# Transfers ordered by first need, background casts from DRAM to DRAM, and another form of the squared ReLU

**Trace summary.** The page is one execution under the profiler, slowest core; times in us unless marked ns, Lnnn a source line. Parts: engine busy times, 40 slices in busy tenths (PEclk is TensorE's granted clock), DMA queues, the critical chain, the costliest instruction groups (busy, mean ns, idle before and its releaser), DMA issues.

```text
span 3532.8 us, 46835 instructions; the slowest of 8 cores (3516.7 to 3532.8 us)
## 1 busy us (share of the span) xinstructions
PE 3190.3 (90%) x16096; PEld 1452.2 (41%) x16096; DVE 1907.8 (54%) x2793; ACT 1204.1 (34%) x2325; POOL 1064.0 (30%) x677
## 2 busy tenths in 40 slices
PE   1896799877998989999998998999999898999998
PEld 0342344433443444444343444444444344444443
DVE  0563464652455467365554457657445557737453
ACT  0451141331432434142352433425142342514131
POOL 1232222432132144243233034434212224414222
PEclk9998899988999999999999999999999999999999
DMA  9768664867645433443534643343463634343442
GB/s 208 196 171 183 158 183 150 207 152 182 209 151 154 167 136 123 167 146 132 184 129 155 200 152 132 132 144 122 149 200 143 188 132 144 129 154 124 156 156 84
DMA packets 83991, 554.94 MB, mean 157 GB/s; under 512 B 9504, under 2 KB 9520, under 8 KB 22192
## 3 DMA queue, kind: packets, MB, share of 16 engines
q1 hardware_dynamic: 71856, 483.73, 38.6%
q0 software_dynamic: 11904, 68.22, 12.1%
HBM read 551.44 MB, written 68.68 MB: 176 GB/s over the span
## 4 chain that ended last, share of the span: by engine, by line
PE 73%; DVE 9%; issue 7%; DMA 5%; ACT 3%; another core or an unknown queue 2%; DVEq 0%; ACTq 0%; POOL 0%; POOLq 0%; SPq 0%
PE ps L601 27%; PE ps L983 21%; PE ps L608 10%; PE ps L1019 6%; DMA mring<-ws 4%; DVE hid L970 2%; DVE xnb L624 2%; PE ps L1026 1%; DMA wsb<-mring 1%; DVE bst L617 1%; PE ps L1020 1%; DVE h L660 1%; PE ps L896 1%; PE ps L918 1%
## 5 line engine op out<-in xcount | busy, mean ns | idle before, releaser
L601 PE MATMUL ps<-xT,mring 128*128 128x512 bf16 x4096 | 944.9, 384 | 44.0 <-DMA mring<-ws 15.8
L983 PE MATMUL ps<-mring,hid 128*128 128x512 bf16 x4096 | 910.5, 383 | 45.2 <-DMA mring<-ws 43.5
L970 DVE TENSOR_TENSOR hid<-tmpa 128x512 bf16<-128x512 f32 x396 | 479.9, 1225 | 291.8 <-ACT tmpa L969 278.3
L983 PEld LDWEIGHTS ps<-mring,hid 128*128 128x128 bf16 x4096 | 402.3, 99 | 533.9 <-issue 70.4
L601 PEld LDWEIGHTS ps<-xT,mring 128*128 128x128 bf16 x4096 | 394.0, 99 | 523.1 <-issue 97.7
L660 DVE SCALAR_TENSOR_TENSOR h<-h,ps 128x512 f32<-128x512 f32 x256 | 174.3, 682 | 710.4 <-PE ps L983 659.4
L969 ACT ACTIVATE tmpa<-ps 128x512 f32<-128x512 f32 x512 | 303.4, 596 | 608.7 <-PE ps L601 507.6
L654 POOL TENSOR_TENSOR h<-h,lnr_sb 128x1024 f32<-128x1024 f32 x128 | 320.6, 2513 | 514.9 <-ACT lnv L620 336.4
L608 PE MATMUL ps<-sring,xT 128*128 128x512 bf16 x2048 | 461.2, 381 | 6.9 <-DMA sring<-ws 5.8
L970 POOL TENSOR_TENSOR hid<-tmpa 128x512 bf16<-128x512 f32 x116 | 127.2, 1100 | 689.4 <-ACT tmpa L969 508.9
L655 POOL TENSOR_TENSOR h<-h,lnr_sb 128x1024 f32<-128x1024 f32 x128 | 329.8, 2585 | 8.7
(11 more groups left out here) (114 smaller groups left out, 2682.3 us busy)
## 6 DMA issues: line engine op xcount, KB each, us to landing
mring<-wsb SPq DMA_DIRECT2D x224, 1024.0 KB, 4.9
sring<-wsb SPq DMA_DIRECT2D x119, 1024.0 KB, 6.0
mring<-ws POOLq DMA_DIRECT2D x32, 1024.0 KB, 16.0
lnr_sb<-lnr SPq DMA_DIRECT2D x32, 1024.0 KB, 6.9
wsb<-mring SPq DMA_DIRECT2D x32, 1024.0 KB, 12.7
sring<-ws POOLq DMA_DIRECT2D x17, 1024.0 KB, 12.6
wsb<-sring SPq DMA_DIRECT2D x17, 1024.0 KB, 13.4
h<-x SPq DMA_DIRECT2D x32, 512.0 KB, 18.0
```

Source lines behind the costliest of these rows:

```text
L601: ins = h.matmul(ps[b.i][:], lhsT=wt[:, (m * 8 + kc) * 128:(m * 8 + kc + 1) * 128], rhs=xT[c][:, kc, :], start=(kc == 0), stop=(kc == 7))
L970: fq = lambda h, i=i, mi=mi: h.tensor_tensor(out=hid[:, mi, :], in0=tmpa[i][:], in1=tmpa[i][:], op=ALU.mult)
L983: ins = h.matmul(ps[b.i][:], lhsT=hid[:, kk, t * 128:(t + 1) * 128], rhs=wt[:, kc * 512:(kc + 1) * 512], start=(kk == 0), stop=(kk == 31))
```

**Timings so far.**

- time, median of 3 runs: 3528.93 us (3527.86 to 3533.42)
- profiled execution, its own time: 3534.38 us
- its span, the slowest of 8 cores: 3532.8 us (3516.7 to 3532.8)
- TensorE matmul busy: 3190.3 us, 90%
- VectorE busy: 1907.8 us, 54%
- ScalarE busy: 1204.1 us, 34%
- GpSimd busy: 1064.0 us, 30%
- granted TensorE clock, mean of this core: 0.965
- chain of waits: TensorE, VectorE, transfers: 73%, 9%, 5%

**Reference program.**

```python
for i in range(2):                       # layer 0: GLA mixer, layer 1: sliding-window attention
    h = layer_norm(alpha * h + mixer_i(h), ln1_g[i], ln1_b[i])
    u = relu(h @ w_up[i])                # 1024 -> 4096
    h = layer_norm(alpha * h + (u * u) @ w_down[i], ln2_g[i], ln2_b[i])
    gate = sigmoid(h @ w_gate[i] + b_gate[i])
    h = h + gate * (p[i] @ w_proj[i])
```

**Modification.** Transfers: x of the first group is put out first; x of the second group, the token-major rows `h`, the ring of the feed-forward and the p inputs each wait (`also`) for a certain load of `sring`. The 16 feed-forward units of layer 1, and x of every later group, are cast from DRAM to DRAM by GpSimd's queue in the background, each after a certain load of `mring`, and then loaded as bf16 by SyncE's queue. The scheduler's assumed transfer rate goes from 190e3 to 350e3 bytes per microsecond, and a cast counts 2.4e6 bytes. Arithmetic: the square of the squared ReLU runs on ScalarE (Square), or on VectorE as the product of the ReLU with the accumulator in PSUM, where it ran on VectorE or GpSimd from SBUF; the accumulator bank is freed after the square and no longer after the ReLU. The normalisation before the transposes (`ln_norm`) may run on ScalarE, and its small factor `nmr` is computed ahead of it.

```diff
+CAST = 2.4e6
-    DMA_RATE = 190e3
+    DMA_RATE = 350e3
 ...
     def name(self, o):
+        for d in o.also:
+            o.deps[id(d)] = d
 ...
+    xtb_d = nc.dram_tensor("xtb", [n_groups, 128, 8 * G], BF16).ap()
 ...
+        loads = {"mring": [], "sring": []}
+        bg = [L0_N + L1_UNITS["up"] + i for i in range(16)]
         def loader(R):
+            mine = loads[R.name]
             for k, (layer, u) in enumerate(R.units):
                 yield Until(lambda k=k: R.may_load(k))
                 buf, res = R.slot(k)
                 uid = u + (L0_N if layer else 0)
+                also = []
+                if R is RM and k < 3:
+                    yield Until(lambda: len(loads["sring"]) > 6)
+                    also = [loads["sring"][6]]
+                if uid in bg:
+                    cast_done.add(uid)
+                    yield Until(lambda uid=uid: f"wsb{uid}" in S.last_w)
                 if uid not in cast_done:
                     cast_done.add(uid)
-                    yield O("pool", lambda h, buf=buf, uid=uid: h.dma_start(out=buf[:], in_=ws_d[uid]), [], [res], 2.0e6, dma_key="c" + res)
+                    o = O("pool", lambda h, buf=buf, uid=uid: h.dma_start(out=buf[:], in_=ws_d[uid]), [], [res], CAST, dma_key="c" + res, also=also)
+                    mine.append(o)
+                    yield o
 ...
+        def caster():
+            todo = [(16 + (3 * i) // 2, i, f"wsb{uid}", wsb_d[uid], ws_d[uid]) for i, uid in enumerate(bg)]
+            for j in range(2, NJ):
+                g, layer = job_of(j)
+                if layer == 0:
+                    todo.append((16 * (j - 2) - 10, 16 + g, f"xtb{g}", xtb_d[g], xt_d[g]))
+            for at, key, name, dst, src in sorted(todo, key=lambda e: e[0]):
+                yield Until(lambda at=at: len(loads["mring"]) > at)
+                yield O("pool", lambda h, dst=dst, src=src: h.dma_start(out=dst, in_=src), [], [name], CAST, dma_key=f"x{key}", also=[loads["mring"][at]])
 ...
         def load_x(c, g):
-            yield O("pool", lambda h: h.dma_start(out=xT[c][:].rearrange("p k t -> p (k t)"), in_=xt_d[g]), [], xn(c), 2e6, dma_key=f"xT{c}")
+            if g < 2:
+                yield O("pool", lambda h: h.dma_start(out=xT[c][:].rearrange("p k t -> p (k t)"), in_=xt_d[g]), [], xn(c), CAST, dma_key=f"xT{c}", also=loads["sring"][1:2] if g else ())
+            else:
+                yield O("sp", lambda h: h.dma_start(out=xT[c][:].rearrange("p k t -> p (k t)"), in_=xtb_d[g]), [f"xtb{g}"], xn(c), 1.05e6, dma_key=f"yT{c}")
 ...
         def load_h(c, g):
+            late = ()
+            if g < 2:
+                yield Until(lambda: len(loads["sring"]) > 4 + 2 * g)
+                late = loads["sring"][4 + 2 * g:5 + 2 * g]
 ...
         def ln_norm(c, t):
-            yield O("dve", lambda h: h.tensor_scalar(out=xnb[:, t, :], in0=h_tok[c][:, t, :], scalar1=mv[c][:, t, 0:1], scalar2=rstd[c][:, t:t + 1], op0=ALU.subtract, op1=ALU.mult),
-                    hn(c, t) + [f"mv{c}_{t}", f"rstd{c}_{t}"], [f"xnb{t}"], 0.8)
             yield O("dve", lambda h: h.tensor_scalar(out=nmr[c][:, t:t + 1], ...), ..., 0.2)
+            fv = lambda h: h.tensor_scalar(out=xnb[:, t, :], in0=h_tok[c][:, t, :], scalar1=mv[c][:, t, 0:1], scalar2=rstd[c][:, t:t + 1], op0=ALU.subtract, op1=ALU.mult)
+            fa = lambda h: h.activation(out=xnb[:, t, :], in_=h_tok[c][:, t, :], func=AF.Identity, scale=rstd[c][:, t:t + 1], bias=nmr[c][:, t:t + 1])
+            yield either([("dve", fv, 1.0), ("act", fa, 1.23)], hn(c, t) + [f"mv{c}_{t}", f"rstd{c}_{t}", f"nmr{c}_{t}"], [f"xnb{t}"])
 ...
-                    yield O("act", lambda h, b=b, i=i: h.activation(out=tmpa[i][:], in_=ps[b.i][:], func=AF.Relu), [b], [f"tmpa{i}"], 0.6, drop=[b])
-                    fq = lambda h, i=i, mi=mi: h.tensor_tensor(out=hid[:, mi, :], in0=tmpa[i][:], in1=tmpa[i][:], op=ALU.mult)
-                    yield either([("dve", fq, 0.88), ("pool", fq, 1.04)], [f"tmpa{i}"], [f"hid{mi}"])
+                    yield O("act", lambda h, b=b, i=i: h.activation(out=tmpa[i][:], in_=ps[b.i][:], func=AF.Relu), [b], [f"tmpa{i}"], 0.6)
+                    fs = lambda h, i=i, mi=mi: h.activation(out=hid[:, mi, :], in_=tmpa[i][:], func=AF.Square)
+                    fq = lambda h, b=b, i=i, mi=mi: h.tensor_tensor(out=hid[:, mi, :], in0=tmpa[i][:], in1=ps[b.i][:], op=ALU.mult)
+                    yield either([("act", fs, 0.63), ("dve", fq, 0.69)], [f"tmpa{i}", b], [f"hid{mi}"], drop=[b])
 ...
-        S.add(loader(RM), 0)
+        S.add(chain_stream(0), 0)
         S.add(loader(RS), 1)
-        S.add(lnr_loader(), 2)
-        S.add(p_loader(), 3)
-        S.add(chain_stream(0), 4)
-        S.add(chain_stream(1), 5)
+        S.add(chain_stream(1), 2)
+        S.add(loader(RM), 3)
+        S.add(lnr_loader(), 4)
+        S.add(p_loader(), 5)
+        S.add(caster(), 6)
+        S.add(load_h(0, 0), 7)
+        S.add(load_h(1, 1), 8)
```

More of the change, by code:

```diff
@@ L42, with __init__ @@
 class Op:
-    __slots__ = ("forms", "eng", "fn", "cost", "reads", "writes", "dma_key", "fill", "drop", "after", "deps", "soft", "done",
+    __slots__ = ("forms", "eng", "fn", "cost", "reads", "writes", "dma_key", "fill", "drop", "after", "also", "deps", "soft", "done",
                  "ready", "rank", "seq", "token", "signal", "clock", "waits", "t0", "t1")
-    def __init__(self, forms, reads, writes, dma_key=None, fill=(), drop=(), after=()):
+    def __init__(self, forms, reads, writes, dma_key=None, fill=(), drop=(), after=(), also=()):
         self.forms = forms
@@ L54, in __init__ @@
         self.after = tuple(after)
+        self.also = tuple(also)
         self.deps = {}
@@ L170, in commit @@
         for b in o.drop:
+            assert b.i not in self.bank_free
             self.bank_free[b.i] = o.t1
@@ L488, in build_nc, with O @@
         psb = [p_[:].bitcast(BF16) for p_ in ps]
-        def O(eng, fn, reads, writes, cost, dma_key=None, fill=(), drop=(), after=()):
-            return Op([(eng, fn, cost)], reads, writes, dma_key, fill, drop, after)
+        def O(eng, fn, reads, writes, cost, dma_key=None, fill=(), drop=(), after=(), also=()):
+            return Op([(eng, fn, cost)], reads, writes, dma_key, fill, drop, after, also)
         def either(forms, reads, writes, drop=()):
@@ L554, in loader @@
                 uid = u + (L0_N if layer else 0)
+                also = []
[5 more added lines that the diff above has]
+                    yield Until(lambda uid=uid: f"wsb{uid}" in S.last_w)
                 if uid not in cast_done:
                     cast_done.add(uid)
-                    yield O("pool", lambda h, buf=buf, uid=uid: h.dma_start(out=buf[:], in_=ws_d[uid]), [], [res], 2.0e6, dma_key="c" + res)
+                    o = O("pool", lambda h, buf=buf, uid=uid: h.dma_start(out=buf[:], in_=ws_d[uid]), [], [res], CAST, dma_key="c" + res, also=also)
+                    mine.append(o)
+                    yield o
                     R.loaded = k + 1
-                    yield O("sp", lambda h, buf=buf, uid=uid: h.dma_start(out=wsb_d[uid], in_=buf[:]), [res], [f"wsb{uid}"], 1.0e6, dma_key="b" + res)
+                    yield O("sp", lambda h, buf=buf, uid=uid: h.dma_start(out=wsb_d[uid], in_=buf[:]), [res], [f"wsb{uid}"], 1.05e6, dma_key="b" + res)
                 else:
-                    yield O("sp", lambda h, buf=buf, uid=uid: h.dma_start(out=buf[:], in_=wsb_d[uid]), [f"wsb{uid}"], [res], 1.05e6, dma_key="l" + res)
+                    o = O("sp", lambda h, buf=buf, uid=uid: h.dma_start(out=buf[:], in_=wsb_d[uid]), [f"wsb{uid}"], [res], 1.05e6, dma_key="l" + res)
+                    mine.append(o)
+                    yield o
                     R.loaded = k + 1
+        def caster():
[7 more added lines that the diff above has]
+                yield O("pool", lambda h, dst=dst, src=src: h.dma_start(out=dst, in_=src), [], [name], CAST, dma_key=f"x{key}", also=[loads["mring"][at]])
         def want(R, layer, u):
@@ L580, in p_loader @@
                 g, layer = job_of(j)
-                yield Until(lambda j=j: state["pT_used"] >= j)
+                yield Until(lambda j=j: state["pT_used"] >= j and len(loads["sring"]) > 5)
+                late = loads["sring"][5:6] if j == 0 else ()
                 if j % 2 == 0:
-                    yield O("pool", lambda h, layer=layer: h.dma_start(out=wpj[:], in_=wpj_d[layer]), [], ["wpj"], 1e6, dma_key="wpj")
-                yield O("pool", lambda h, layer=layer, g=g: h.dma_start(out=pT[:].rearrange("p k t -> p (k t)"), in_=pt_d[layer, g]), [], ["pT"], 5e5, dma_key="pT")
+                    yield O("pool", lambda h, layer=layer: h.dma_start(out=wpj[:], in_=wpj_d[layer]), [], ["wpj"], 1e6, dma_key="wpj", also=late)
+                yield O("pool", lambda h, layer=layer, g=g: h.dma_start(out=pT[:].rearrange("p k t -> p (k t)"), in_=pt_d[layer, g]), [], ["pT"], 5e5, dma_key="pT", also=late)
                 state["pT"] = j + 1
         def load_x(c, g):
```

(19 more changed lines are left out.)

**Predicted.** TensorE sets the time over the whole program; where the change acts, transfers and VectorE hold it up. From 3528.9 us, -48 - 40 + 13 - 50 = -125 us gives 3404 us, 8 in 10 between 3335 and 3465 us.

**Effect.** Faster: a run takes 3.0% less time than it did.

The changed kernel takes 3428.77 us in the median where the kernel before takes 3529.15 us: a ratio of 0.9704, 95% interval 0.9681 to 0.9727. The profiled execution has a span of 3417.0 us on its slowest core.

A forecast was written before the change was run, and what follows sets the result against it.

The forecast's parts named there:

- terms for the transfers: Start and feed-forward weights: -48 us for the first matmul, -40 us for the weights, 13 us given back.
- term for the arithmetic: Steady stage: 396 squares leave VectorE's slow form, normalisation may go to ScalarE; half of 99.4 us of waits goes, -50 us.
- First matmul near 25 us: At the start: x goes out first, so TensorE's 72.9 us wait for the cast of x shrinks, -48 us.
- Feed-forward weights: 320 to 400 and 618 to 800 us: background casts and earlier start cut TensorE's losses, -40 us; later first loads, +13 us.
- Half of the 99.4 us of waits for the normalisation goes: Steady stage: TensorE's 70.2 and 29.2 us waits for VectorE's normalisation fall by about half, -50 us.
- the squares' 1225 ns: Steady stage: 396 squares in VectorE's slow form take 1225 ns each, 479.9 us in all, and leave that form.
- The strongest way to the other side: First three feed-forward blocks: planned at 350 GB/s against 217 shown, TensorE waits for weights; about 3560 us, chance of slower 0.06.
- The accumulator bank held longer: Steady stage: the accumulator bank is held until the square is done, priced at nothing.

**Why the prediction was right, and which terms were wrong.**

The time forecast was 3404 us, and 3428.77 us came out: a gain of 100 us where the sum had 125. Direction and size are right, but partly by luck: two errors in the sum cancel. Its terms for the transfers, -75 us together, came to nothing at the end, and its term for the arithmetic, -50 us, came to some 124.

The main cause of the measured gain is the arithmetic, above all the squares of the feed-forward. With the arithmetic alone, and every transfer as before, the kernel took 3406 us, ratio 0.962; with the squares alone 3434 us, ratio 0.971; with the transfers alone 3503 us, ratio 0.989. Below, a lead is by how much earlier than in the kernel before a job's down projection ends, and the plan is the order of the instructions that the program's scheduler fixes from an assumed transfer rate; leads and stretches are medians of the eight cores.

*First matmul near 25 us instead of 72.9, -48 us.* Right for the wait itself: the first matmul starts at 16.4 us, and with the transfers alone the first job's down projection ends 37.5 us earlier. But in the whole change nothing of it is left at the end.

*Feed-forward weights: the background casts remove most of one loss, -40 us, with 13 us given back by the later start of their ring.* Too large, and wrong in its reason. With the transfers alone the lead goes from 37.5 us after the first job to -1.8 after the second, 55.0 after the fourth and 43.0 at the end, where the sum has 75 for all that the transfers do. And the background casts do not carry it: with layer 1's weights cast at first use again, the changed kernel leads by 91.9 us after the fourth job, against 81.0 us with the casts, and its median core ends at 3399.8 us, against 3401.9 us. Not foreseen was their price in the second job, where they share the transfer engines with its own loads (busy share 0.90 instead of 0.57 between 441 and 618 us); without them that job ends 35 us earlier.

*Half of the 99.4 us of waits for the normalisation goes, -50 us.* This is the term that was mis-sized. Those waits did fall by half, to 46.1 us (33.8 and 12.3) with the arithmetic alone, but the arithmetic alone is worth 124 us on the median core, of which about 87 lie in the last twelve jobs (2313 against 2400 us). Over the spans of the slowest cores, 127 us apart, TensorE sat idle for 97 us less (245.4 against 342.5 us) and was busy for 30 us less, at a mean granted clock of 0.980 against 0.965. So beside the 53 us of the waits that the prediction counted, 44 us of other idle time and 30 us of matmul time went, and these the sum left out.

The prediction took the squares' 1225 ns for the cost of a slow form, where 123 of 396 squares were held up beside GpSimd, to 2413 ns in the mean, and the others took about 690 ns: an estimated 212 us of delay on VectorE (123 times the difference). A square that takes 4.9 us holds back everything behind it in VectorE's fixed order: normalisation, residual additions, transposed copies. That its price was so spread over many waits of TensorE is argued from these rows; no run shows it by itself. Nor is it known how much of the squares' 101 us comes from the end of the hold-ups and how much from moving 390 of the 512 squares to ScalarE.

*The strongest way to the other side: the plan's assumed transfer rate of 350 GB/s puts matmuls ahead of weights that have not landed.* The mechanism was there, left out of the sum and put in the wrong place. It was priced for the first three feed-forward blocks; in those the same rate went with the better plan (a lead of 75.9 us after the third job, against 23.8 us with the rate put back to 190). It struck in the last twelve jobs, which take 2358 us with it and 2313 us without. With the changed kernel planned at 350 for the first four jobs and at 190 after them, the time was 3377 us, ratio 0.954, and the waits for transfers in the later jobs, 30.3 us in the changed kernel, were gone.

So on the median core the whole change is +124 from the arithmetic, +43 from the transfers and their plan early (81.0 against 38.2 us after the fourth job), and -44 from the plan later: 123.6 us measured. The transfers' half of the change was worth nothing at the end as it stood. *The accumulator bank held longer is priced at nothing:* no run took this apart; what it costs is inside the squares' 101 us.

Left open: whether at the start the better plan comes from the assumed rate alone or needs the new order of transfers too. With the rate put back, the new order gave no more than the arithmetic alone (34.1 against 38.2 us after the fourth job); the rate without the new order was not run.

**What to carry to other kernels.**

When an instruction's mean is far above its median, look at what ran beside it before calling the form slow. Moving such work to another engine or to another operand can be worth more than the waits that the profile names: here the squares gave 101 us. A lead that appears early in a table of stages need not be there at the end; run each half of a change alone, and compare the time of the later stages by themselves. In a kernel whose order is planned from assumed durations, the assumed transfer rate is a parameter with its own effect, and one value need not suit a start that is bound by transfers and a later stage that is not.

**What the runs showed of the hardware.**

VectorE's product of two SBUF operands was held up beside GpSimd's operations on `h`, up to 4917 ns against a median of 693; with one operand in PSUM its longest was 690 ns, beside GpSimd or not. The change did not end all hold-ups: where the normalisation stays on VectorE, from SBUF to SBUF, 46 of 76 now take over 1000 ns, and each of these overlaps a GpSimd instruction. Its lines, of the kernel before and of the kernel after (duration ns: min/median/max):

```profile
L624 DVE TENSOR_SCALAR xnb<-h,mv,rstd x128: 760/814/2922, 165.5 to 3501.0; 128x1024 bf16<-128x1024 f32 x128
```

```profile
L668 DVE TENSOR_SCALAR xnb<-h,mv,rstd x76: 800/1512/2765, 126.3 to 3385.4; 128x1024 bf16<-128x1024 f32 x76
```

Loads of the same 1 MB differ by what they load into and when. In the kernel after, from 1010 to 3365 us, copies into the feed-forward ring landed in 4.9 us in the median, but in up to 18.2 us, and copies of x in 15.3 us in the median. The plan at 350 bytes per ns allows 5.0 us (1.05 MB at that rate, and a constant of 2.0 us in the scheduler), the plan at 190 7.5 us. So a rate that fits the median of the commonest load leaves nothing for the others; with 190 for the later jobs, TensorE's waits for transfers there were gone.
